# Attention's neighbourhood jobs: where VectorE adds the position bias

## What was changed

The wait for the scores and for the table, and the addition, leave `front` for a function of their own, `bias`. In step i it is called for job i+1, as VectorE's last instruction of the step, behind `take(i-2)`. `front(i)` waits for its own engine's steps and then takes the maximum. The instructions are otherwise the same.

```
+            def bias(job):
+
+                dve.wait_ge(qk_done, job.i + 1)
+                w = (0, 1, 1, 2)[job.b]
+                dve.wait_ge(tb_in[job.t % 2], 16 * (job.t // 2 + 1))
+                table = tb[job.t % 2].rearrange("p (h w c) -> p h w c", h=2, w=3)[:, :, w, :]
+                me(V.tensor_tensor(score(job)[:, :, 0:2 * WIN], score(job)[:, :, 0:2 * WIN], table, ALU.add))
+
             def front(job):
 
                 i, q = job.i, job.i % 4
                 mx, nm = st[:, 0, q, :], st[:, 1, q, :]
                 dve.wait_ge(qk_done, i + 1)
                 if job.kind == "nl":
-                    w = (0, 1, 1, 2)[job.b]
-                    dve.wait_ge(tb_in[job.t % 2], 16 * (job.t // 2 + 1))
-                    table = tb[job.t % 2].rearrange("p (h w c) -> p h w c", h=2, w=3)[:, :, w, :]
-                    me(V.tensor_tensor(score(job)[:, :, 0:2 * WIN], score(job)[:, :, 0:2 * WIN], table, ALU.add))
                     me.wait()
...
                     if i >= 2:
                         take(jobs[i - 2])
+                    if i + 1 < len(jobs) and jobs[i + 1].kind == "nl":
+                        bias(jobs[i + 1])
                 dve.wait_ge(kv_out, 32)
```

## The program it belongs to

```
s_band = jnp.einsum('brqhd,brkhd->bhrqk', qg, kg) * scale + bias[None]
s_band = jnp.where(in_win[None, None, None], s_band, -jnp.inf)
s_ctx = jnp.einsum('brqhd,bkhd->bhrqk', qg, k_ctx) * scale
p = jax.nn.softmax(jnp.concatenate([s_band, s_ctx], axis=-1), axis=-1)
o = (jnp.einsum('bhrqk,brkhd->brqhd', p[..., :n_band], vg)
     + jnp.einsum('bhrqk,bkhd->brqhd', p[..., n_band:], v_ctx))
```

## The kernel as it stood

| | |
|---|---|
| time, median of 3 runs | 2957.63 us (2953.05 to 2960.02) |
| the profiled execution's own time | 2956.48 us |
| its span | 2954.7 us |
| TensorE busy over the span | 2854.5 us (97%) |
| VectorE busy | 1753.5 us (59%) |
| ScalarE busy | 1107.5 us (37%) |
| from 753 to 776 us: TensorE, VectorE, ScalarE busy, TensorE's granted clock | 18.76, 16.05, 18.18 us; 0.85 |
| from 776 to 797 us | 14.70, 14.26, 18.59 us; 1.00 |
| from 797 to 819 us | 14.62, 13.19, 18.73 us; 1.00 |

### Profiler output for the unedited kernel

One profiled execution on the slowest core, in us unless ns is written; L12 is line 12 of the kernel. 1 busy time (PEld: TensorE's weight loads), 2 busy tenths in 40 slices (PEclk: granted clock), 3 DMA queues, 4 the chain that ended last, 5 costly groups with the idle time before them and its releaser, 6 DMA issues.

```text
span 2954.7 us, 47164 instructions
## 1 busy us (share of the span) xinstructions
PE 2854.5 (97%) x19366; PEld 2703.4 (91%) x19366; DVE 1753.5 (59%) x2640; ACT 1107.5 (37%) x1750; POOL 254.4 (9%) x201
## 2 busy tenths in 40 slices
PE   8999999998799999999999999999979999999997
PEld 5999999986589999999999999999945699999997
DVE  6567666647666555657564646457778747432334
ACT  5311126446865211146211126753334446211123
POOL 0000002000020000011000002000048511000002
PEclk9999999999999999999999999999999999999998
DMA  6545444420034544443543434632221133322233
GB/s 227 164 147 188 143 147 140 153 71 31 23 122 136 162 138 138 148 149 116 160 157 121 152 110 135 176 98 76 68 75 33 58 106 118 113 85 67 75 104 114
DMA packets 106968, 350.33 MB, mean 119 GB/s; under 512 B 11137, under 2 KB 29825, under 8 KB 106497
## 3 DMA queue, kind: packets, MB, share of 16 engines
q1 hardware_dynamic: 101122, 338.27, 36.1%
q10 hardware_dynamic: 5632, 9.05, 0.9%
HBM read 336.66 MB, written 10.62 MB: 118 GB/s over the span
## 4 chain that ended last, share of the span: by engine, by line
PE 85%; DVE 6%; ACT 3%; issue 3%; POOL 3%; DMA 0%; ACTq 0%; SPq 0%; DVEq 0%; POOLq 0%
PE P L1680 79%; PE P L1631 2%; ACT pb L884 1%; POOL mraw L687 1%; PE P L1739 1%; POOL toff L691 1%; DVE wl L1123 1%; DVE st L1253 0%; DVE xl L1163 0%; DVE xs L1425 0%; PE P L1883 0%; DVE st L1257 0%; DVE toff L1460 0%; PE P L2005 0%; DVE ft L1155 0%
## 5 line engine op out<-in xcount | busy, mean ns | idle before, releaser
L1680 PE MATMUL P<-xh,wh 128*128 128x320 f32 x4016 | 1018.4, 313 | 7.8 <-DVE xl L1163 6.6
L1680 PE MATMUL P<-xh,wl 128*128 128x320 f32 x4016 | 1005.1, 309 | 0.0
L1680 PE MATMUL P<-xl,wh 128*128 128x320 f32 x4016 | 1004.6, 309 | 0.0
L770 ACT CAST wh<-raw 128x1024 fp32r<-128x1024 f32 (+1 forms) x431 | 482.2, 1119 | 965.3 <-PE P L1680 809.0
L1123 DVE TENSOR_TENSOR wl<-raw,wh 128x1024 fp32r<-128x1024 f32 (+1 forms) x431 | 564.7, 1310 | 293.0 <-ACT wh L770 292.8
L1680 PEld LDWEIGHTS P<-xh,wh 128*128 128x128 f32 x4016 | 696.0, 188 | 16.6 <-issue 7.0
L1680 PEld LDWEIGHTS P<-xl,wh 128*128 128x128 f32 x4016 | 695.4, 188 | 2.8 <-issue 0.4
L1680 PEld LDWEIGHTS P<-xh,wl 128*128 128x128 f32 x4016 | 695.0, 188 | 0.0
L1680 PE MATMUL P<-hh,wh 128*128 128x320 f32 x1408 | 382.3, 312 | 0.0
L1680 PE MATMUL P<-hl,wh 128*128 128x320 f32 x1408 | 377.1, 308 | 0.0
L1680 PE MATMUL P<-hh,wl 128*128 128x320 f32 x1408 | 377.0, 308 | 0.0
(11 more groups left out here) (240 smaller groups left out, 2423.2 us busy)
## 6 DMA issues: line engine op xcount, KB each, us to landing
raw<-wgu_d SPq DMA_DIRECT2D x216, 512.0 KB, 3.8
mraw<-wmod_d SPq DMA_DIRECT2D x128, 512.0 KB, 3.6
raw<-wdB_d SPq DMA_DIRECT2D x64, 704.0 KB, 4.1
raw<-wdA_d SPq DMA_DIRECT2D x32, 704.0 KB, 5.4
raw<-ain_d SPq DMA_DIRECT2D x28, 512.0 KB, 3.5
raw<-sz_d SPq DMA_DIRECT2D x26, 512.0 KB, 3.9
raw<-sx_d SPq DMA_DIRECT2D x24, 512.0 KB, 3.5
raw<-aout_d SPq DMA_DIRECT2D x16, 512.0 KB, 3.5
```

What stands on the lines that cost most here:

```text
L770: nc.scalar.copy(wh[:, u.u % SPLITS, 0:n], raw[:, u.u % 2, 0:n]).then_inc(hi_done, 1)
L1680: ins = nc.tensor.matmul(P[:, u.banks[i], 0:C], w[:, u.u % SPLITS, k * 128:(k + 1) * 128], m[:, k, C * h:C * h + C], start=(k == 0 and w i ...
```

## A guess before measuring

The prediction took the exponentials-to-VectorE loop to set the neighbourhood jobs' pace, winning only ScalarE's idle time. About 1.4 us a set gave 4.1 us for three, plus 0.8 us for the first: about 4.9 us, hence 2952.7 us (2949.2 to 2956.6).

## Timing with the edit

The kernel needs nearly the same time, 0.28% less.

| | before | after |
|---|---|---|
| time, median | 2954.84 us (8 runs, 2953.05 to 2960.02) | 2948.89 us (8 runs, 2945.35 to 2950.24) |
| span of the profiled execution | 2954.7 us | 2947.1 us |
| its own time | 2956.48 us | 2948.93 us |

The ratio is 0.9972 with a 95% interval of 0.9963 to 0.9981: the kernel is 5.6 to 10.9 us faster. The two medians of the table are 5.95 us apart, the middle of the ratio is 8.3 us; both lie in that interval. The two traces differ by 7.6 us.

A forecast was written before the change was run, and what follows sets the result against it.

The forecast's parts named there:

- the sum of 4.9 us: Neighbourhood jobs: about 1.4 us a set, 4.1 us for three sets, plus 0.8 us for the first set.
- The first set, 0.8 us, for TensorE's lower clock in it: First set: counted only 0.8 us, since score matmuls take 1.22 us at lower clock and TensorE is on the chain.
- b = 2 and b = 3, 0.33 us each: Before these jobs' exponentials: ScalarE's idle time of about 0.33 us goes wholly, and ScalarE sets the pace there.
- b = 0, nothing: At b = 0: no gain; behind the older job's output the addition runs at about the same time, the maximum starts unchanged.
- The term of b = 1: Before the exponentials of b = 1: of 0.75 us ScalarE idle time, the addition's 0.70 us goes.
- The way to the slower side: Addition behind the older output delays reciprocal, scaling and transposes some 0.4 us in 16 jobs: 2964 us; slower 0.04.

## Review

### Why the prediction was wrong

**The main cause of the measured gain** is that the bias addition left the loop in which ScalarE's exponentials release VectorE's reciprocal, addition, maximum and negation, and these the next exponentials. With it there a set of five jobs (one of context queries, nc, and four of neighbourhood attention, nl, b = 0 to 3) took 15.80 us from one job's exponentials to the same job's in the next set, and in its new place 14.06 us, when TensorE is at full clock; with the addition deleted altogether from the kernel after it took 13.70 us, so little of it is left on the path. Four sets give 6.9 us, and the whole kernel became 5.6 to 10.9 us faster.

**The direction and the mechanism held for b = 1, 2 and 3.** The prediction said that the loop through VectorE sets the pace before, that ScalarE would set it afterwards, and that the addition fits into VectorE's idle time behind the older output. The trace after shows each: the exponentials' wait for VectorE fell from 8.0 to 1.0 us, and for b = 1, 2 and 3 they start without a wait; the 1.0 us left are three waits of 0.33 us at b = 0. With the addition moved ahead for b = 1, 2 and 3 alone the ratio was 0.9973, with it moved for b = 0 alone 1.0002.

**What failed is the size.** 2952.7 us was forecast, 4.9 us under the 2957.63 us of the three runs then known; 2948.89 us was measured, 0.3 us outside the range of 2949.2 to 2956.6 us. Three terms of the sum of 4.9 us were too small; measured in the sets, the sum is 6.9 us:

- *The first set, 0.8 us, for TensorE's lower clock in it.* It brings 1.67 us between two traces in which the low clock costs it nothing (16.02 to 14.35 us from its nc to the next). The score matmuls of 1.22 us in the trace before were taken for a property of this set; in a second trace of the same kernel the low clock came 1.4 us earlier in the set, lasted half as long and cost nothing. Even where it costs time on both sides the set brings more than was counted, 1.20 us (16.65 us in the first trace before, 15.45 us in the second trace after); the other two pairings give 2.30 and 0.57 us. One trace's stretch at the low clock was priced as if it cost the same in every execution. By the undisturbed pair this is the largest error, 0.9 us.
- *b = 2 and b = 3, 0.33 us each.* They bring 0.45 and 0.47 us. 0.33 us was ScalarE's idle time in front of the exponentials, but an engine that isn't held up starts the next instruction before the last has ended: in the kernel after the exponentials begin 0.11 us before the scaling ends. What is won is the idle time of the trace and this overlap. The Trainium skill, ScalarE: Activation LUTs, section What ACT_TABLE_LOAD costs, says that back-to-back ACTIVATEs overlap by about 93 ns; an estimate by that page is 0.33 + 0.09 = 0.42 us, and the trace agrees nearly, with 0.11 us of overlap. In three sets this is 0.8 us.
- *b = 0, nothing.* It brings 0.11 us a set. The addition does start just behind the older output, as forecast, but the reciprocal now stands behind it and largely within it: from the output's end to the maximum it was 0.86 us and is 0.71 us with this addition alone moved. In three sets, 0.3 us.

With these the sum is 4.9 + 0.9 + 0.8 + 0.3 = 6.9 us. The term of b = 1 was right: 0.70 us forecast, 0.70 us measured.

The terms are 2.0 of the 3.8 us between the forecast and the measured time. The rest is not in the mechanism. The forecast set out from a median of three runs, 2957.63 us; that of the eight runs is 2954.84 us, 2.8 us lower, and from there the same 4.9 us would have given 2949.9 us. Against that, the two medians of eight runs are 0.9 us closer to each other than the 6.9 us of the sets. That the measured time lies just outside the range is therefore in part chance; that the terms were too small is read from the sets.

**The way to the slower side** was that the addition delays the reciprocal behind it by 0.4 us a job. Such a delay is there, but small: in the kernel after, VectorE comes to the reciprocal without idle time in several jobs, and once, at the first nl job, the scaling waits 0.5 us for it. It costs no time at b = 1, 2 and 3: with the addition deleted altogether the intervals that begin there are 2.87 us as with it. With the addition done twice it does, and a set is back at about 15.8 us.

**What stays open.** The ratio's middle, 8.3 us, is above the 6.9 us that the sets explain, and the difference of the medians, 5.95 us, below it; all lie in the interval. Two pairs of traces of before and after differ by 7.6 and 3.8 us in their spans and by 7.5 and 5.8 us in attention; the 2.0 us that the kernel after loses outside attention in the second pair were not traced to a cause. That ScalarE sets the pace for b = 1, 2 and 3 is read from its missing waits and from the deleted addition; no run made ScalarE's work itself shorter.

### What to carry to other kernels

When two engines hand a loop to and fro, list each one's whole work for a turn: taking a step off the waiting path is worth the distance to the other engine's pace, here 3.33 to 2.87 us a job, not the step's 0.70 us. Read that distance from where the engine runs unheld, or add the overlap of its instructions to its idle time. And look at a second trace before a low-clock stretch of one set is priced into a forecast; where the whole time spreads by more than the effect, intervals between the same instruction in undisturbed turns show it to a few hundredths of a microsecond.

### What was not expected of the hardware

TensorE's clock fell to its lower level for some microseconds in the first set of neighbourhood jobs in six of eight traces, not always at the same place: from 758.6 to 765.4 us in one trace of the kernel before, from 753.5 to 756.9 us in the other. Ahead of it TensorE had been busy 39.08 of 45 us (700 to 745 us) in the first of these, at the higher level, and just as long in the first trace of the kernel after, where the clock did not fall. What it cost differed too: nothing in two of these six traces, 0.7 us in the first trace of the kernel before, 1.1 us in the second of the kernel after, 1.1 us again with the addition ahead for b = 1, 2 and 3 only, and with the addition done twice one interval of 3.12 us became 4.81 us. In the second trace of the kernel after six transposes took 1.51 us for the usual 0.85:

```profile
756.91 1.51 PE L1761 MATMUL P<-cst,pb 128*128 128x128 f32 x6 [0.15 <-ACT pb L893]
```
